# The last tile's scores between two pairs of banks, its y and output in halves, its stores from SyncE; residuals behind the bias additions

### Which function is being tuned?

```python
# x (4, 8192, 1024); 8 heads of 64; CHUNK 64, 8 left chunks; one layer
mod = c @ w_ada + b_ada;  shift, scale, gate = split(mod, 3)
h = rms_norm(x, norm_g) * (1 + scale) + shift
proj = h @ w_in                                  # q | k | v | u (512 each) | z (1024)
q, k = rms_norm(q, q_norm_g), rms_norm(k, k_norm_g)   # per head
a_out = chunk_attention(q, k, v, rel_bias)       # own chunk and 8 left chunks, softmax
p_out = multiscale_pool(u, w_pool, pool_scale)   # trailing means minus the frame, per-group linear
y = concat([a_out, p_out]) * silu(z)             # 512 attention columns, 512 pool columns
x = x + gate * (y @ w_out)
```

### Which lines change?

Five edits go together.

The first is in every step that emits one tile (10 to 35): on DVE `residual` 0 moves behind `add_bias` 3, and `residual` 1 behind `add_bias` 4 (`scale_qT` stands between them). The same operations run, in another order.

The others are in the tail. The loops now end after step 35, and a written-out tail of each engine stands in place of steps 36 and 37. (a) The scores of tile 35 alternate: units 0, 2 and 4 go into `S_`, units 1 and 3 into banks 1 and 3, one bank for each `par` (`score_bank`). So a unit's scores wait for the reader of the unit before the last. `add_bias` of unit 3 becomes two operations of 512 columns. (b) y of tile 35 goes in halves: the pool half by a DMA transpose of its own (`turn_pool`, SP), the attention half by four PE transposes into `S_` (`turn_y_last`) and a copy by ACT (`copy_yT_last`). (c) The output of tile 35 goes in halves of the contraction too: `outp_half(35, n, 1)` takes the four pool blocks, `outp_half(35, n, 0)` the four attention blocks. The outputs of tiles 34 and 35 use banks (2, 0) and (1, 3) in place of (1, 0) and (1, 0). (d) Tile 35 is stored in two halves of 512 columns, each by SP once its residual is added; POOL keeps the stores of all other tiles. `y_pool(35)` moves behind `add_bias(35, 3)`, `y_att(35)` between the two residuals of tile 34.

```diff
+        def score_bank(j, u, par):
+            return bank[(1, 3)[par]] if j == LAST and u % 2 else S_[:, par, :]
         def out_bank(j, n):
+            if j >= LAST - 1:
+                return ((2, 0), (1, 3))[j - LAST + 1][n]
...
+            def turn_pool(j):
+                sp.wait_ge(S["ypool_set"], no(j))
+                sp.wait_ge(S["out_mm"], 2 * (no(j) - NYT))
+                sp.dma_start_transpose(out=yT[j % NYT][:, 512:1024].rearrange("p (a b) -> p a b", b=128), in_=yb[j % 2][:, 512:1024]).then_inc(S["yT_in%d" % (j % 2)], 16)
+            def store_half(j, n):
+                i = j - NHALO
+                sp.wait_ge(S["out_set"], 2 * i + n + 1)
+                sp.dma_start(out=out[i * 128:(i + 1) * 128, n * 512:(n + 1) * 512], in_=xr[i % XRR][:, n * 512:(n + 1) * 512]).then_inc(S["out_last%d" % n], 16)
-            for s in range(6, STEPS):
+            for s in range(6, LAST + 2):
...
+            turn_pool(LAST)
+            store_half(LAST, 0)
+            store_half(LAST, 1)
+            sp.wait_ge(S["out_last0"], 16)
+            sp.wait_ge(S["out_last1"], 16)
...
+                elif j == LAST and u == 1:
+                    take(1)
+                    take(3)
+                elif j == LAST and u < 4:
+                    pe.wait_ge(S["p_set"], unit(j, u - 2))
+                elif j == LAST:
+                    pe.wait_ge(S["s_biased"], biased(j, 2))
...
+            def turn_y_last(j):
+                pe.wait_ge(S["yatt_set"], no(j))
+                pe.wait_ge(S["s_biased"], biased(j, 4))
+                for kc in range(4):
+                    t = pe.transpose(out=S_bf[:, 0, kc * 128:(kc + 1) * 128], in_=yb[j % 2][:, kc * 128:(kc + 1) * 128], identity=ident[:])
+                t.then_inc(S["y_turned"], 1)
+            def outp_half(j, n, half):
+                b = out_bank(j, n)
+                if half == 1:
+                    pe.wait_ge(S["yT_in%d" % (j % 2)], turned(j))
+                    pe.wait_ge(S["s_biased"], biased(j, 3))
+                else:
+                    pe.wait_ge(S["yT_set"], no(TDMA))
+                for kc in range(4 * half, 4 * half + 4):
+                    m = pe.matmul(bank[b][:, :], lhsT=yT[j % NYT][:, kc * 128:(kc + 1) * 128], rhs=Wob[:, kc, n * 512:(n + 1) * 512], start=(kc == 4), stop=(kc == 3))
...
-                if b is not None and a is None:
-                    pv(b, 3)
                 if b is not None:
                     pv(b, 4)
+            scores(LAST, 0)
+            scores(LAST, 1)
+            scores(LAST, 2)
+            pv(LAST, 0)
+            scores(LAST, 3)
+            pv(LAST, 1)
+            scores(LAST, 4)
+            pv(LAST, 2)
+            pv(LAST, 3)
+            outp(LAST - 1, 0)
+            pv(LAST, 4)
+            outp(LAST - 1, 1)
+            outp_half(LAST, 0, 1)
+            turn_y_last(LAST)
+            outp_half(LAST, 1, 1)
+            outp_half(LAST, 0, 0)
+            outp_half(LAST, 1, 0)
...
+            def copy_yT_last(j):
+                act.wait_ge(S["y_turned"], no(TDMA))
+                act.wait_ge(S["out_mm"], 2 * (no(j) - NYT))
+                act.activation(out=yT[j % NYT][:, 0:512], in_=S_bf[:, 0, 0:512], func=AF.Copy).then_inc(S["yT_set"], 1)
...
+                if j == LAST and u % 2:
+                    for par in range(2):
+                        cs = slice(par * 512, (par + 1) * 512)
+                        t = dve.tensor_tensor(out=sbb[(n - 1) % 2][:, cs], in0=score_bank(j, u, par)[:, :], in1=biasT[:, u - 2, cs], op=ALU.add)
+                    t.then_inc(S["s_biased"], 1)
+                    return
...
+            def later(s):
+                return len(emitted(s)) == 1
...
-                if outs:
+                if outs and not later(s):
                     residual(outs[0], 0)
...
                 if outs:
-                    residual(outs[0], 1)
+                    residual(outs[0], 0 if later(s) else 1)
                 if a is not None and by_dma(a):
                     scale_qT(a)
                 if b is not None:
                     add_bias(b, 4)
+                if outs and later(s):
+                    residual(outs[0], 1)
...
+            gate_z(LAST, 1)
+            y_att(LAST - 1)
+            add_bias(LAST, 2)
+            add_bias(LAST, 3)
+            y_pool(LAST)
+            add_bias(LAST, 4)
+            residual(LAST - 1, 0)
+            y_att(LAST)
+            residual(LAST - 1, 1)
+            residual(LAST, 0)
+            residual(LAST, 1)
...
+            corner(LAST, 0)
+            corner(LAST, 1)
+            store(LAST - 1)
```

More of the change, by code:

```diff
@@ L40 @@
 NU = 5
+LAST = NT - 1
 SEMAPHORES = (
@@ L551, in _ @@
             turn_k(NHALO - 1)
-            for s in range(NHALO, STEPS):
+            for s in range(NHALO, LAST + 1):
                 a, b, c, nxt = stages(s)
@@ L771, in _ @@
                     tanh_z(j, 1)
+            for u in range(NU):
+                expo(LAST, u)
+            copy_yT_last(LAST)
         @block.vector
```

11 lines of the change are left out of this document (6 added, 5 removed), and 2 rows, old and new, of the table SEMAPHORES.

### Where does the old version spend its time?

How to read it: one execution, slowest core, us unless ns; L and a number is a source line. 1 busy time by engine, 2 the same in 40 slices (tenths; PEclk the granted TensorE clock), 3 DMA queues, 4 the chain that set the end, 5 groups by cost and what they waited for, 6 DMA issues and landing times.

```text
span 738.6 us, 15994 instructions; the slowest of 8 cores (729.4 to 738.6 us)
## 1 busy us (share of the span) xinstructions
PE 638.0 (86%) x5180; PEld 319.0 (43%) x5180; DVE 499.8 (68%) x652; ACT 386.0 (52%) x665; POOL 225.9 (31%) x248
## 2 busy tenths in 40 slices
PE   0247768877999999999999999999999999999962
PEld 0013623444444444444444444544444444444531
DVE  5556187568665677777777777777777777777641
ACT  0126444554654556556666666655665556655540
POOL 1104133056321333333333333333333333333200
PEclk9998898988999999999999999999999999999987
DMA  8999569131635455554556455555565565444331
GB/s 247 302 302 324 182 203 312 39 115 58 165 109 142 115 126 133 130 132 134 136 129 130 130 129 129 130 132 133 135 136 133 126 136 133 103 104 112 86 104 54
DMA packets 112503, 107.27 MB, mean 145 GB/s; under 512 B 89891, under 2 KB 90403, under 8 KB 112294
## 3 DMA queue, kind: packets, MB, share of 16 engines
q1 hardware_dynamic: 107814, 89.47, 48.4%
q0 software_dynamic: 4608, 16.78, 5.6%
HBM read 68.21 MB, written 16.78 MB: 115 GB/s over the span
## 4 chain that ended last, share of the span: by engine, by line
PE 76%; DMA 8%; DVE 4%; issue 3%; ACT 3%; SPq 3%; POOL 2%; DVEq 0%; ACTq 0%; POOLq 0%
PE bank L403 43%; PE bank L510 16%; PE Sc L464 7%; PE O L487 6%; DMA sb_shared<-w_ada 2%; DMA sb_xt<-xo 2%; DMA sb_xt<-xh 2%; SPq L239 2%; POOL sb_rq L1046 1%; PE O L528 1%; DVE sb_hb L783 1%; DMA sb_xr<-w_ada 1%; DMA sb_late<-sb_late 1%; PE bank L438 1%; PE bank L439 1%
## 5 line engine op out<-in xcount | busy, mean ns | idle before, releaser
L403 PE MATMUL bank<-sb_Wb,sb_hT 128*128 128x512 bf16 x1608 | 383.4, 388 | 15.0 <-ACT sb_Wb L707 3.6
L403 PEld LDWEIGHTS bank<-sb_Wb,sb_hT 128*128 128x128 bf16 x1608 | 149.9, 99 | 188.1 <-issue 34.1
L694 ACT ACTIVATE sb_shared<-sb_shared 128x1024 bf16<-128x1024 f32 x96 | 101.5, 1057 | 143.3 <-DVE sb_shared L853 143.3
L510 PE MATMUL bank<-sb_Wob,sb_late 128*128 128x512 bf16 x512 | 124.1, 387 | 6.9 <-DMA sb_late<-sb_late 6.3
L853 DVE TENSOR_TENSOR sb_shared<-Sc,sb_biasT 128x1024 f32<-128x1024 f32 x96 | 117.0, 1219 | 18.5 <-PE Sc L464 17.1
L691 ACT ACTIVATE sb_shared<-Sc,sb_bcol 128x256 bf16<-128x256 f32 x256 | 100.3, 478 | 13.9 <-PE Sc L464 13.9
L837 DVE SCALAR_TENSOR_TENSOR sb_shared<-sb_shared,bank 128x512 f32<-128x512 f32 x64 | 43.9, 688 | 82.9 <-ACT sb_shared L671 82.9
L1046 POOL TENSOR_TENSOR sb_rq<-sb_ssq,sb_mhalf 128x8 f32<-128x8 f32 x32 | 79.0, 2470 | 61.1 <-DVE sb_ssq L794 61.1
L1057 POOL MEMSET sb_shared<- 64x256 bf16 x64 | 19.3, 302 | 200.8 <-ACT sb_shared L691 200.8
L464 PE MATMUL Sc<-sb_qT,sb_kT 64*128 64x128 bf16 x1280 | 64.8, 221 | 14.2 <-DVE sb_shared L853 5.2
L487 PE MATMUL O<-sb_Vaug,sb_shared 128*128 128x65 bf16 x1280 | 67.8, 195 | 7.4 <-ACT sb_shared L694 4.5
(11 more groups left out here) (73 smaller groups left out, 500.3 us busy)
## 6 DMA issues: line engine op xcount, KB each, us to landing
sb_xt<-xo SPq DMA_DIRECT2D x32, 512.0 KB, 5.4
sb_xr<-xo SPq DMA_DIRECT2D x32, 512.0 KB, 5.4
out<-sb_xr POOLq DMA_DIRECT2D x32, 512.0 KB, 5.2
sb_shared<-w_in SPq DMA_DIRECT2D x18, 512.0 KB, 11.5
sb_shared<-w_ada SPq DMA_DIRECT2D x16, 512.0 KB, 12.6
sb_xr<-w_ada SPq DMA_DIRECT2D x8, 512.0 KB, 6.5
sb_xr<-w_out SPq DMA_DIRECT2D x8, 512.0 KB, 5.2
sb_xt<-xh SPq DMA_DIRECT2D x4, 512.0 KB, 13.1
```

The lines of the kernel that those rows point to most:

```text
L403: m = pe.matmul(bank[b][:, :], lhsT=hT[j % 3][:, kc, :], rhs=Wb[:, kc, n * 512:(n + 1) * 512], start=(kc == 0), stop=(kc == 7))
L510: m = pe.matmul(bank[b][:, :], lhsT=yT[j % NYT][:, kc * 128:(kc + 1) * 128], rhs=Wob[:, kc, n * 512:(n + 1) * 512], start=(kc == 0), stop= ...
L694: act.activation(out=pT[n % NPT], in_=sbb[(biased(j, u) - 1) % 2], func=AF.Exp).then_inc(S["p_set"], 1)
```

### What were the times without the change?

| | |
|---|---|
| time, median of 3 runs (lowest to highest) | 739.38 us (737.52 to 740.19) |
| the profiled execution's own time | 740.09 us |
| its span on the slowest core, core 3 | 738.6 us |
| spans of the 8 cores | 729.4 to 738.6 us |
| PE busy, DVE busy, ACT busy, POOL busy (share of the span) | 86%, 68%, 52%, 31% |
| chain that ended last, share of the span: PE, DMA, DVE, ACT | 76%, 8%, 4%, 3% |

### Faster or slower?

Change in run time: -2.4%.

| | before | after |
|---|---|---|
| time, median of 4 runs (lowest to highest), us | 739.25 (737.52 to 740.19) | 722.24 (721.52 to 723.68) |
| ratio, with its 95% interval | | 0.9764 (0.9741 to 0.9788) |
| profiled execution: own time and span on the slowest core, us | 740.09 and 738.6 (core 3) | 723.68 and 722.2 (core 4) |
| one step, steps 11 to 35, mean of all cores, us | 17.888 | 17.707 |
| tail: first pool matmul of step 35 to the span's end, mean of all cores (lowest to highest), us | 34.92 (34.41 to 35.76) | 21.70 (20.01 to 22.38) |

A forecast was written before the change was run, and what follows sets the result against it. PE bounds the steps, and the tail is a chain from engine to engine with PE mostly idle. 4.4 (residuals) + 10.5 (tail) = 14.9 off the profiled 740.09 gives 725.2, from the median 724.5; range 720.0 to 730.5.

The forecast's parts named there:

- Part 1, the residuals: Steps 10 to 35: `add_bias` 3 ahead of `residual` 0 ends the stall of `scores` 4, 0.17 us a step, 4.4 us.
- The margin of 0.10 us: `scores` 4 could start at 698.52 and PE gets there at 698.62, so the stall goes by only 0.10 us.
- Part 2, up to the burst: Tail, score phase of tile 35: `pv` 3 ends at 711.75, and from then PE has work without a gap.
- by 710.57 as now: Tail: y of tile 34 has landed by 710.57, unchanged, before PE's burst from 711.75.
- Part 3, the burst and the clock: PE's last burst: 7.95 us to 719.7 at full clock, plus one clock loss of 1.9, so PE ends at 721.6.
- the clock stays up: Rival: PE is busy enough in the score phase, the burst ends at 719.7, 1.9 less: 722.6; chance 0.16.
- Part 4, the end: From PE's end to the span's end: 1.05 + 2.3 + 3.1 = 6.45 against 7.44 now, span's end 728.05.
- 3.1 us from there to 738.6 that I leave as they are: Span's end: the 3.1 us behind the last store's landing at 735.5 were kept unchanged in the forecast.
- 6 to 7 us from PE's last matmul to the end: A sign that the prediction is right: the span ends 6 to 7 us after PE's last matmul.
- The residual order gave its gain: Rival denied here: in the steps `scores` 4 wait as before and only the tail counts, 728.9; chance 0.18.
- the pool matmuls never waited for `residual` 1: Rival denied here: `residual` 1 comes too late for the pool matmuls each step, 754.9 at 1 us a step; chance 0.06.
- the halves overlap: Rival denied here: the second half store's data wait until the first has landed, 1.3 us more, 725.8; chance 0.05.

The follow-up runs named there:

- experiment 8: The kernel after, with both residuals of steps 10 to 35 right behind `add_bias` 3: 724.81 us in one execution.
- experiment 5: The kernel after, with all scores of tile 35 in the one pair `S_` and unit 3's bias in one operation: ratio 0.9787.
- experiment 9: The kernel after, with the first output half of tile 34 ahead of `pv` 3 on PE: 720.88 us, ratio 0.9751.
- experiment 7: The kernel after, with 13 spare products of 512 columns in PE's gaps of tile 35's score phase: 720.96 us, ratio 0.9714.
- experiment 3: The kernel before, with tile 35's whole store issued by SP in place of POOL: 736.82 us, ratio 0.9946.
- experiments 1 and 2: The kernel before with only the new residual order: 735.95 us; the kernel after with the old order, so the tail alone: 726.90 us.
- experiment 4: The kernel after, with tile 34's store issued by SP as well: 723.22 us, ratio 0.9764.

### Why was the prediction right, and what was mis-sized?

In the profiled executions the span fell by 738.6 - 722.2 = 16.4: 4.5 in 25 steps (25 x 0.181), 13.3 in the tails of the two slowest cores (35.51 to 22.19), less 1.4 because the slowest core after reached step 10 later (257.33 against 255.89). The prediction had 14.9.

- **Part 1, the residuals: right.** 0.181 us a step where 0.17 was taken, 4.7 us in place of 4.4. The margin of 0.10 us held on every core. The row on longer waits of the scores has no counterpart after, which fits the 0.01 more, but no run takes these waits apart from the others. `scale_qT`, `add_bias` 4 and `residual` 1 moved back as worked out, and `residual` 1 is over at 698.10, 1.9 us ahead of the pool matmul at 700.01: the cover that was predicted. That `residual` 1 also moved was not needed (experiment 8).
- **Part 2, up to the burst: right in the number, in part by luck.** The burst starts 8.7 us after step 35's pool matmul on the mean of the cores, predicted 711.75 - 703.09 = 8.66. But `pv` 3 ends at 8.3, sooner than worked out, and on seven cores PE then waits for the y of tile 34. The prediction had that landed "by 710.57 as now", which is 7.48; it lands at 8.2 to 8.7. The two errors cancel. The second bank pair is what brings `pv` 3 forward by 3.1 and the burst by 2.7 (experiment 5).
- **Part 3, the burst and the clock: right.** On core 4 PE ends 18.67 us after the pool matmul, predicted 18.5. There is one low stretch, which costs about 2.0 us (18.39 on the seven cores with it, 16.40 on the one without), where 1.9 was taken (2.4 in experiment 9, 18.96 against 16.54). One core of eight without it is the rival "the clock stays up", on one core. The time is the slowest core's, so it didn't count. The Trainium skill, TensorE: Matmul & The Clock Gate, section "HAM oscillation — how this bites in real kernels", which lays the fall of the clock to gaps on PE, agrees with experiment 7: with most of the gaps filled, 1.00 on all cores.
- **Part 4, the end: the term that was mis-sized.** From PE's end to the span's end it is 722.2 - 718.68 = 3.52 on core 4, where 6.45 was predicted. The landing (2.0 for each half, 2.3 taken) and the handovers were about right. What failed is "3.1 us from there to 738.6 that I leave as they are". These microseconds don't belong to the landing of any store. They are POOL's DRAIN of 2.68 us, which could start only when POOL's wait for its own last store was over, and they went when SP took over that store and that wait (experiment 3: 2.8 of them). The prediction had seen it only as a bound of the range ("which another engine's last wait may shorten"), and its sign "6 to 7 us from PE's last matmul to the end" did not come. With 3.52 in place of 6.45 the predicted tail is 10.5 + 2.9 = 13.4, and 13.2 was measured.
- **The rivals.** The residual order gave its gain (experiments 1 and 2), on core 4 the pool matmuls never waited for `residual` 1 (and the step is 17.70 to 17.71 on every core), and the second half store ended 0.8 us behind the first (issues at 718.8 and 719.6, each landing after 2.0), so the halves overlap. By the prediction's own terms the first half leaves SP 0.14 us behind PE's end, not 0.05; it measured 0.08. The Trainium skill's rule to coalesce small transfers (DMA: Bandwidth & Descriptors, section "Rules for kernel authors") doesn't decide here (it names 64 KB, and these halves have 256): the whole store by SP needs 3.02 from the last residual to the end (experiment 3), the halves 2.47 with no POOL store in their way (experiment 4).
